# Second expert table of an expert layer: gathered rows for two of four tiles replaced by a streamed table

## What was changed

Of the second table, tile 0 and tile 3 still gather rows. For tiles 1 and 2 the weights are spread over all 16384 experts: for each token, one matmul of a one-hot matrix of `i`, scaled by the weight, against a one-hot matrix of `j` gives its 128 x 128 weights. The whole table is then read once in 128 blocks of 1 MB, and each block is multiplied by the spread weights of both tiles and summed in PSUM. Tile 1's spread weights (8 MB) go through DRAM, tile 2's stay in SBUF. All of tile 3's sums are on VectorE. The last stage's ring has 5 rows, and the samples' rows are placed between those of tile 3. The samples' ids and inputs are brought to all partitions by way of DRAM. The paces of `G.bg` change, and the Gelu of the first group moves behind a merge.

```diff
-
+def first_plan(ring):
 
     number = itertools.count()
-    tables = []
-    for _table in range(2):
-        picks = {t: [Pick(ring, next(number), t, k) for k in range(PICKS)] for t in tiles}
-        tables.append((picks, [Pick(ring, next(number), None, b) for b in range(NS)] if samples else []))
-    return tables
+    u_picks = [[Pick(ring, next(number), t, k) for k in range(PICKS)] for t in (0, 1)]
+    return u_picks, [Pick(ring, next(number), 0, k) for k in range(PICKS)]
+
+
+class LastPlan:
+
+
+    EVERY = 12
+
+    def __init__(self, ring):
+        number = itertools.count()
+        self.u = {t: [Pick(ring, next(number), t, k) for k in range(PICKS)] for t in (2, 3)}
+        self.mixed, self.u_rows = [], []
+        for k in range(PICKS):
+            self.mixed.append(Pick(ring, next(number), 3, k))
+            if k % self.EVERY == self.EVERY - 1 and len(self.u_rows) < NS:
+                self.u_rows.append(Pick(ring, next(number), None, len(self.u_rows)))
+                self.mixed.append(self.u_rows[-1])
+        self.v_rows = [Pick(ring, next(number), None, b) for b in range(NS)]
 
...
             for t in (0, 1):
                 pool.wait_ge(n.routed, t + 1)
-                for pick in u_picks[0][t]:
+                for pick in u_picks[t]:
                     gather_row(nc, pool, u, n.eid[:, t, pick.k:pick.k + 1], pick)
                     if t == 1 and pick.k == RING:
                         nc.gpsimd.dma_start(n.hx[:, 0, :], x1_dram[0:P, :]).then_inc(n.x1_loaded, 16)
-            for t in (0, 1):
-                for pick in v_picks[0][t]:
-                    gather_row(nc, pool, v, n.eid[:, t, pick.k:pick.k + 1], pick)
-                    if t == 0 and pick.k == RING:
-                        nc.gpsimd.dma_start(n.hx[:, 1, :], x1_dram[P:2 * P, :]).then_inc(n.x1_loaded, 16)
-                    if t == 1 and pick.k == RING:
-                        nc.gpsimd.dma_start(y_prompt[0:P, :], n.hx[:, 0, :]).then_inc(n.stored, 16)
+            for pick in v_picks:
+                gather_row(nc, pool, v, n.eid[:, 0, pick.k:pick.k + 1], pick)
 
...
+        if t == 1 and piece == 3:
+            nc.vector.tensor_copy(n.ij[:, :, :], n.first_router.e01[:, :, :])
...
-    for t in (0, 1):
-        dve.wait_ge(n.x1_loaded, 16 * (t + 1))
-        for pick in v_picks[0][t]:
-            add_row(nc, dve, pick, n.dots[:, t, pick.k:pick.k + 1], n.hx[:, t, :])
-            yield "row"
+    dve.wait_ge(n.x1_loaded, 16)
+    for pick in v_picks:
+        add_row(nc, dve, pick, n.dots[:, 0, pick.k:pick.k + 1], n.hx[:, 0, :])
+        yield "row"
...
+    BATCH, BANKS, PIECES, SLOTS_V, GROUP = 4, 2, 4, 4, 4
+    BATCHES = P // BATCH
+    PER_PIECE = BATCHES // PIECES
...
+        own_slot = sb("v", [P, D])
+        v_slots = [own_slot[:, :], n.hx[:, 0, :], qT[:, :, :].rearrange("p h c -> p (h c)")[:, 0:D], h2[:, 0, :]]
+        spread1 = n.sk[:, :, :].rearrange("p (s g) t -> p s g t", s=2)
+        sample_scores = n.hx[:, 1, :].rearrange("p (g k) -> p g k", k=PK)
+        sample_row = n.hx[:, 1, :]
+        x3, x1_, x2 = s0[:, :, :].rearrange("p g k -> p (g k)"), router.s1[:, :, :].rearrange("p g k -> p (g k)"), n.hx[:, 1, :]
+        xs = h2[0:NS, 2, :]
+        ring = Ring([n.ring[:, s, :] for s in range(RING)], n.last_landed, n.last_used,
+                    before=[(n.used[s], -(-(3 * PICKS - s) // RING)) for s in range(RING)])
+        plan = LastPlan(ring)
...
         @block.gpsimd
         def _(pool):
-            for t in tiles:
+            for t in (2, 3):
                 pool.wait_ge(n.routed, t + 1)
-                for pick in u_picks[t]:
+                for pick in plan.u[t]:
                     gather_row(nc, pool, u, eid[:, t - 2, pick.k:pick.k + 1], pick)
-                    if t == 2 and pick.k == RING + MORE:
-                        nc.gpsimd.dma_start(y_prompt[P:2 * P, :], n.hx[:, 1, :]).then_inc(n.stored, 16)
-            pool.wait_ge(n.sample_routed, 1)
-            for pick in u_rows:
-                gather_row(nc, pool, u, eids[:, pick.k:pick.k + 1], pick)
-            for t in tiles:
-                for pick in v_picks[t]:
-                    gather_row(nc, pool, v, eid[:, t - 2, pick.k:pick.k + 1], pick)
-            for pick in v_rows:
+                    if t == 2 and pick.k == RING:
+                        nc.gpsimd.dma_start(y_prompt[0:P, :], n.hx[:, 0, :]).then_inc(n.stored, 16)
+            for pick in plan.mixed:
+                if pick.tile is None:
+                    pool.wait_ge(n.sample_routed, 1)
+                    gather_row(nc, pool, u, eids[:, pick.k:pick.k + 1], pick)
+                else:
+                    gather_row(nc, pool, v, eid[:, 1, pick.k:pick.k + 1], pick)
+            for pick in plan.v_rows:
                 gather_row(nc, pool, v, eids[:, pick.k:pick.k + 1], pick)
...
         @block.tensor
         def _(pe):
-            for j in range(3):
-                if j:
-                    pe.wait_ge(shifted, j)
-                key_scores(nc, ps_s, qT, j * P, P if j < 2 else NS, n.sk).then_inc(scored, 1)
-            pe.wait_ge(n.routed, TILES + 1)
-            nc.tensor.transpose(ps_t[:, 0, :], router.ef[0:NS, :], n.ident[0:NS, 0:NS])
-            nc.tensor.transpose(ps_t[:, 1, :], gate[0:NS, 2, :], n.ident[0:NS, 0:NS]).then_inc(turned, 1)
-            pe.wait_ge(onehot_loaded, 16)
-            pe.wait_ge(n.sample_routed, 1)
-            for b in range(NS):
-                if b >= 2:
-                    pe.wait_ge(dotted, b - 1)
-                for c in range(4):
-                    last = nc.tensor.matmul(ps[:, b % 2, c * 512:(c + 1) * 512], onehot[:, b * P:(b + 1) * P],
-                                            h2[0:NS, 2, c * 512:(c + 1) * 512], start=True, stop=True)
-                last.then_inc(spread, 1)
+            def turn_ids(tile, pair, weights):
+                for a, src in enumerate((pair[:, 0, :], pair[:, 1, :], weights)):
+                    last = nc.tensor.transpose(ps_g[:, 3, a * P:(a + 1) * P], src, n.ident)
+                last.then_inc(ids_turned, 1)
+
+            def outer_products(first):
+                for m in range(first, first + BATCHES):
+                    pe.wait_ge(pair_made, m + 1)
+                    if m >= BANKS:
+                        pe.wait_ge(outer_saved, m - BANKS + 1)
+                    for k in range(BATCH):
+                        last = nc.tensor.matmul(ps_g[:, m % BANKS, k * P:(k + 1) * P], left[:, m % 2, k, :], right[:, m % 2, k, :],
+                                                start=True, stop=True)
+                    last.then_inc(outer_done, 1)
+
+            key_scores(nc, ps_s, qT, 0, P, n.sk).then_inc(scored, 1)
+            turn_ids(0, n.ij, n.dots[:, 1, :])
+            pe.wait_ge(scores_saved, 1)
+            key_scores(nc, ps_s, qT, P, P, n.sk).then_inc(scored, 1)
+            pe.wait_ge(scores_saved, 2)
+            key_scores(nc, ps_s, qT, 2 * P, NS, n.sk).then_inc(scored, 1)
+            outer_products(0)
             pe.wait_ge(weighted, 1)
-            for i, pick in enumerate(on_pe):
-                pe.wait_ge(spread_weights, i + 1)
-                pe.wait_ge(*pick.landed)
-                for c in range(4):
-                    last = nc.tensor.matmul(ps[:, pick.tile % 2, c * 512:(c + 1) * 512], wdiag[:, i // ON_PE % 2, i % ON_PE, :],
-                                            pick.row[:, c * 512:(c + 1) * 512],
-                                            start=(pick.k == ON_DVE), stop=(pick.k == PICKS - 1))
-                last.then_inc(pick.used[0], 1)
+            turn_ids(1, ij, dots[:, 0, :])
+            outer_products(BATCHES)
+            pe.wait_ge(sample_saved, 1)
+            pe.wait_ge(outer_saved, 2 * BATCHES)
+            for i in range(P):
+                pe.wait_ge(v_loaded[i % SLOTS_V], 16 * (i // SLOTS_V + 1))
+                if i % GROUP == 0:
+                    g = i // GROUP
+                    pe.wait_ge(spread1_loaded[g % 2], 16 * (g // 2 + 1))
+                rows = v_slots[i % SLOTS_V]
+                for a, weights in enumerate((spread1[:, i // GROUP % 2, i % GROUP, :], spread2[:, i, :])):
+                    for c in range(4):
+                        last = nc.tensor.matmul(ps[:, a, c * 512:(c + 1) * 512], weights, rows[:, c * 512:(c + 1) * 512],
+                                                start=(i == 0), stop=(i == P - 1))
+                last.then_inc(v_used, 1)
...
+            def save_outer(m):
+                act.wait_ge(outer_done, m + 1)
+                k = m % BATCHES * BATCH
+                nc.scalar.copy(spread2[:, :, k:k + BATCH], ps_g[:, m % BANKS, :].rearrange("p (t i) -> p i t", t=BATCH)
+                               ).then_inc(outer_saved, 1)
+
+            save_ids(0)
+            exp_gate(0, P)
+            act.wait_ge(scored, 3)
+            nc.scalar.copy(sample_scores[0:NS], ps_s[0:NS]).then_inc(sample_saved, 1)
+            for m in range(2 * PER_PIECE):
```

(217 more changed lines are left out.)

75 lines of the change are left out of this document (40 added, 35 removed).

## The program it belongs to

```python
def block(hb):                                   # hb: 128 tokens
    q = (hb @ p['peer_wq']).reshape(tb, PEER_HEADS, 2, PEER_DKEY // 2)
    s = jnp.einsum('nhpk,hpek->nhpe', q, p['peer_subkeys'])
    v, ix = lax.top_k(s, PEER_TOPK)
    cand = (v[:, :, 0, :, None] + v[:, :, 1, None, :]).reshape(tb, PEER_HEADS, -1)
    cid = (ix[:, :, 0, :, None] * PEER_KEYS + ix[:, :, 1, None, :]).reshape(tb, PEER_HEADS, -1)
    sc, sel = lax.top_k(cand, PEER_TOPK)
    eid = jnp.take_along_axis(cid, sel, axis=-1)
    g = jax.nn.softmax(sc, axis=-1)
    act = jax.nn.gelu(jnp.einsum('nd,nhkd->nhk', hb, p['peer_u'][eid]), approximate=False)
    w = g * act
    return jnp.einsum('nhk,nhkd->nd', w, p['peer_v'][eid])
```

## The kernel as it stood

| kernel before | value |
|---|---|
| median of 3 runs | 5477.09 us (5465.55 to 5478.81) |
| span of the profiled execution | 5474.0 us |
| TensorE matmul busy | 3583.8 us, 65% |
| VectorE busy | 2960.8 us, 54% |
| GpSimd busy | 1904.3 us, 35% |
| ScalarE busy | 370.5 us, 7% |
| moved by DMA | 1520.15 MB, mean 278 GB/s |
| of it, the queue of the gathers | 1094.78 MB, 49.4% of the 16 engines' span |

### Profiler output for the unedited kernel

One profiled execution on the slowest core, in us unless ns is written; L12 is line 12 of the kernel. 1 busy time (PEld: TensorE's weight loads), 2 busy tenths in 40 slices (PEclk: granted clock), 3 DMA queues, 4 the chain that ended last, 5 costly groups with the idle time before them and its releaser, 6 DMA issues. The chain is left out here.

```text
span 5474.0 us, 38889 instructions
## 1 busy us (share of the span) xinstructions
PE 3583.8 (65%) x14748; PEld 2821.5 (52%) x14748; DVE 2960.8 (54%) x3776; ACT 370.5 (7%) x907; POOL 1904.3 (35%) x1048
## 2 busy tenths in 40 slices
PE   7889977989979769943568868975400000266667
PEld 6778854878868547832457758864300000122222
DVE  1120224010028865656844674575799999865554
ACT  1010101010010000000210010000000000000000
POOL 0000000000002544323433542443457677766664
PEclk9899977999989769975758965997755555577878
DMA  4434331434437989876667987997779998999998
GB/s 143 149 109 154 129 117 48 136 126 147 176 116 284 334 306 395 314 305 248 248 262 287 392 320 296 355 410 269 294 289 422 387 408 332 416 363 422 422 421 359
DMA packets 395964, 1520.15 MB, mean 278 GB/s; under 512 B 41138, under 2 KB 93714, under 8 KB 259098
## 3 DMA queue, kind: packets, MB, share of 16 engines
q0 software_dynamic: 150336, 1094.78, 49.4%
q1 hardware_dynamic: 215618, 410.26, 21.6%
q10 hardware_dynamic: 29824, 12.62, 0.9%
HBM read 1498.50 MB, written 23.23 MB: 278 GB/s over the span
## 5 line engine op out<-in xcount | busy, mean ns | idle before, releaser
L2044 POOL DMA_INDIRECT ring<-in_peer_u,eid x256 | 471.5, 1842 | 2399.4 <-DVE gate L2130 1693.1
L2044 POOL DMA_INDIRECT ring<-in_peer_v,eid x256 | 496.7, 1940 | 684.2 <-DVE hx L2054 614.0
L1902 PE MATMUL m_psg<-hT,W 128*128 128x256 f32 (+1 forms) x3072 | 686.6, 386 | 26.2 <-DVEq L158 25.0
L2054 DVE SCALAR_TENSOR_TENSOR hx<-ring,dots,hx 128x2048 f32<-128x2048 f32 x256 | 601.6, 2350 | 96.3 <-DMA ring<-in_peer_v,eid 81.8
L1902 PEld LDWEIGHTS m_psg<-hT,W 128*128 128x128 f32 x3072 | 589.3, 192 | 120.6 <-DVEq L158 27.0
L2049 DVE SCALAR_TENSOR_TENSOR ring<-ring,hx 128x2048 f32<-128x2048 f32 x256 | 577.1, 2289 | 91.4 <-DMA ring<-in_peer_u,eid 62.9
L474 PE MATMUL pr_ps<-hT,W 128*128 128x256 f32 (+1 forms) x1536 | 344.3, 387 | 3.6 <-DVEq L158 3.6
L2044 POOL DMA_INDIRECT ex_more<-in_peer_u,ex_eid x138 | 283.8, 2057 | 123.8 <-DVE ex_more L2049 83.6
L474 PEld LDWEIGHTS pr_ps<-hT,W 128*128 128x128 f32 x1536 | 295.9, 193 | 50.5 <-DVEq L158 3.9
L2049 DVE SCALAR_TENSOR_TENSOR ex_more<-ex_more,h 128x2048 f32<-128x2048 f32 x138 | 309.0, 2288 | 10.5 <-DMA ex_more<-in_peer_u,ex_eid 10.2
L2312 PE MATMUL ex_ps<-ex_more,ex_wdiag 128*128 128x512 f32 x408 | 217.1, 694 | 120.5 <-DMA ex_more<-in_peer_v,ex_eid 116.5
(11 more groups left out here) (490 smaller groups left out, 4924.1 us busy)
## 6 DMA issues: line engine op xcount, KB each, us to landing
W<-in_w_in SPq DMA_DIRECT2D x200, 1024.0 KB, 5.2
W<-in_w_branch SPq DMA_DIRECT2D x48, 1024.0 KB, 8.3
W<-in_w_out SPq DMA_DIRECT2D x32, 1024.0 KB, 5.1
W<-in_w_mem_kv SPq DMA_DIRECT2D x16, 1024.0 KB, 5.1
W<-in_peer_wq SPq DMA_DIRECT2D x16, 1024.0 KB, 5.0
ms_keys<-in_cache_mem_k SPq DMA_DIRECT2D x8, 1024.0 KB, 11.8
mv_vals<-in_cache_mem_v SPq DMA_DIRECT2D x8, 1024.0 KB, 11.3
na_x<-in_x_prompt SPq DMA_DIRECT2D x4, 1024.0 KB, 7.0
```

The source lines that it names most:

```text
L1902: last = nc.tensor.matmul(out[:, b, 0:C], n.W.slot(unit)[:, k, b * P:(b + 1) * P], rows[:, k0 + k, 0:C], start=(first and k == 0), stop=(f ...
L2044: nc.gpsimd.indirect_dma_start(pick.row, None, table, bass.IndirectOffsetOnAxis(ids, 0)).then_inc(pick.landed[0], 16)
L2054: nc.vector.scalar_tensor_tensor(x, pick.row, weight, x, ALU.mult, ALU.add).then_inc(pick.used[0], 1)
```

## Expected

The prediction took the kernel before as DMA-bound from about 4000 us on, with row operations riding in the stages ahead. Sum: 5477 us, minus 115 in the front, plus 30 in the last stage, about 5390 us; range 5270 to 5500.

## Measured

Change in run time: -2.6%.

The changed kernel took 5327.87 us (median of 4 runs, 5324.71 to 5331.7), against 5471.32 us for the kernel before on the same chip. The ratio is 0.974, with a 95% interval of 0.9724 to 0.9755: 143 us faster. The profiled execution has a span of 5322.9 us.

The account below looks back on a forecast made before the run.

Parts of the forecast that it names:

- one term for the front: Second group's stages before its last: some 80 row operations fewer at 2.35 us, 188 us of VectorE, 115 us counted as path.
- bound by DMA from 4000 us on: Kernel before, from about 4000 us: DMA engines set the pace, 398 GB/s at share 0.97, 422 GB/s at 1.01.
- 1620 against 1590: Length of the second group's last stage in us, changed kernel against kernel before; entered the sum as +30 us.
- The stretch up to the point where tile 2's weights are known: Start of the last stage: 10 left-over rows, two routings, 128 dots and 32 pair batches, 490 to 530 us.
- The gap from there to the stream: Last stage, between tile 2's weights being known and the streamed table's start: 60 us.
- a batch of one-hot pairs: Last stage, before tile 2's weights are known: 32 pair batches at 1.4 us each, 45 us.
- Bytes set the end of the last stage: Behind the point where tile 2's weights are known: about 440 MB at 422 GB/s, 1040 us; TensorE and VectorE need less.
- TensorE's term: Stream in the last stage: 8 matmuls a block at 532 ns, 4.3 us a block, 545 us in all, not setting the end.
- The strongest way to lose: Last stage's ring cut from eleven rows to five: 390 GB/s, 85 us more, about 5540 us; slower by over 0.3%: 0.15.

## Looking back

### Why the prediction was right, and where its terms were off

**The outcome.** I forecast 5390 us (5270 to 5500), faster. It took 5327.9 us: inside the range, in the direction forecast, with 143 us gained where 87 was said.

**The main cause of the gain.** Call the stages of the second group ahead of its last one the front; the first group's row operations (one dot or one weighted addition of a gathered row, 2.29 or 2.35 us of VectorE) are slipped into it, and what is left of them is done in the last stage. The changed kernel spends 185 us less in the front: the last stage starts at 3725 us instead of 3910. It has 384 row operations to put there, where the kernel before put 474 and left 38 for the last stage. The new last stage, with the streamed table in it, gives back 34 us (1598 us instead of 1564). The kernel before without tile 1's 128 second-table rows, and nothing else left out, took 5263.2 us against 5471.0: these rows cost 208 us, though they looked like filling for a VectorE that is busy 54% of the span. The new paces and the Gelu's new place alone, with all rows kept, made the kernel before slower, 5499.6 us, since 112 rows instead of 38 were pushed into the last stage. So the steps add up: tile 1's rows gone, -208 us; their sum and tile 2's brought back by the stream and the rest of the new last stage (the changed kernel with the old paces, 5390.0 us), +127 us; new paces, -62 us; together -143 us.

**The front was mis-sized: 115 us forecast, 185 us measured.** The sum had one term for the front, that some 80 row operations leave it, 188 us of VectorE, of which 115 us were counted as path, those in the norms above all. The number of rows was nearly right (90, that is 474 less 384, or 212 us), and so was their worth by themselves: the changed kernel with the old paces has these 90 rows fewer and a front 124 us shorter. What failed is that the new paces and the Gelu's new place stood in the sum at nothing, without a reason. They took another 61 us off the front and 62 us off the kernel. With the old paces nothing was won up to the last branch's projection (its last matmul at 3174 us, before 3175), since the rows run out only in the last merge; the new paces spread the lack over all stages, so that 119 us were won before the output projection and not only in the norms (68 us became 30 us) and behind them. That the old paces' kernel took the forecast 5390 us to the microsecond is luck in part: its front was 124 us shorter and not 115, its last stage 37 us longer and not 30.

**Whether these rows cost as work of VectorE or as traffic was not tested alone,** as the gathers left with the additions. The traces say mostly VectorE: TensorE's waits in the front that end with VectorE fell from 280 to 137 us, those that end with DMA from 269 to 219 us. With the old paces on the changed kernel they were 208 and 236 us. The new paces also brought 62 us of waits for ScalarE's queue (16 us before, 78 us after), which nothing here takes apart.

**The kernel before was not bound by DMA from 4000 us on, as the forecast had it.** Up to 4704 us, in routing and dots, VectorE was full (766 of 794 us) at a DMA share of 0.88; where that share reached 0.97 (4200 to 4400 us), VectorE was busy for 198.72 of 200 us, and for all the rows of the dots it waited only 13 us; only in the weighted sums behind it did the DMA engines set the pace (0.97, 399 GB/s). The sum did not use this step, as it took the last stage's old length from the trace.

**The last stage was forecast well, 1620 against 1590, and measured 1598 against 1564.** These are the lengths of the last stage in us, after against before. The difference of 34 us is close to the forecast's 30, though each length was some 25 us too long: the stage began at 3910 us and not 3880, 38 rows were left and not 50, and none in the changed kernel. The stretch up to the point where tile 2's weights are known took 457 us, where 490 to 530 was said. The gap from there to the stream (the matmuls that read the whole table, block by block) took 83 us and not 60: a store of spread weights was waited for, 32.76 us, and a batch of one-hot pairs took 1.78 us of VectorE and not 1.4 (114.1 us for 64).

**Bytes set the end of the last stage, as forecast.** I put about 440 MB at 422 GB/s, 1040 us, behind the point where tile 2's weights are known. From the stream's start on it was 428.88 MB in 1058 us, at 420 GB/s in nearly every slice. With the table's loads left out, all but four, the kernel ended 140 us earlier, and it was then TensorE's 880 us of stream that set the end. With half of the stream's matmuls left out it took 5321.6 us, a ratio of 0.972 to the kernel before where the changed kernel has 0.974. A busy share of 100% on TensorE was no proof of a bottleneck.

**TensorE's term was wrong by a factor of 1.6.** I gave the stream 545 us, 8 matmuls a block at 532 ns. It took 880 us. A float32 matmul stands in the trace as two records, and 532 ns is the busy time of one record (217.1 us by 408 in the weighted sums before), so a matmul there was 1064 ns, at a mean granted clock of 0.77. The 1024 matmuls of the stream stand as 2048 records, 430 ns apart, so one takes 859 ns at a granted clock of 1.00, that is 2.4 GHz: about 2060 cycles for 512 columns, four a column. Counting records for matmuls was a factor of 2, and the higher clock gave part of it back. The Trainium skill, "FP8 and Floating Point Precision", "TensorE Precision Notes", says that true float32 takes four passes through the array; the trace agrees with its four cycles a column. The miss changed nothing in the sum, since 880 us is still under the 1058 us that the bytes take, but it left 178 us of margin where I had seen 500.

**The strongest way to lose, a ring of five rows, is a real cost, but not here.** The ring is the set of buffers that gathered rows land in; the last stage had eleven and now has five. I priced that at 85 us, with gathers at 390 GB/s. In the kernel before, the last ring cut to five rows cost 166 us (5639.9 us against 5474.1), with 357 GB/s instead of 421 GB/s in the weighted sums. Two things made it up: 52 us came before the sums, where VectorE waited 51 us for rows instead of 13, and 123 us in the sums, where GpSimd waited 286 us for slots that TensorE's matmuls held, instead of 165 (the stage itself began 9 us earlier). The changed kernel has five rows as well and shows 420 GB/s. Up to four streamed blocks are in flight beside its gathers, but it does not need them for the rate: from 5180 to 5285 us, behind the stream, it moves 422 GB/s with the five rows alone. There only VectorE holds the slots. That this is why five suffice is read from these traces; no run changed who holds the slots and nothing else. In the changed kernel's first 457 us the ring is not what limits: VectorE is busy for 442 us.

### What to carry to other kernels

Background work put into another stage's gaps is not free just because its engine is half idle on average: take it out once and time the kernel; here 128 such rows were worth 208 us. When less of it is left, pace it anew, and give that a term of its own in the sum: here the new paces were worth 62 us with rows gone, and cost 29 us with all rows kept, as the work came back at the end. Before a table is streamed, add up the bytes behind the point from which it can start, and count matmul time by calls and not by trace records.

### What the runs showed of the hardware

- One core's gathers of 1 MB (128 rows of 8 KB) held 421 GB/s with eleven buffers and 357 GB/s with five, when matmuls held some of the slots; landing took 19.6 us and 8.4 us. With five buffers that only VectorE held they moved 422 GB/s (over 105 us), with a landing in 8.9 us.
- Gathers and streamed loads on two kinds of queue shared the engines without loss: 420 GB/s together. A gather of the last stage landed in 17.6 to 17.9 us (medians), most of them beside the stream, against 8.9 us behind it.
- A float32 matmul of 128 x 512 in a long run of them took 859 ns at a granted clock of 1.00 and stood as two records of 592 ns each, which overlap; neither the mean of a record nor the busy time by record is the time of a matmul.
